# Other column counts for the two dense expert stages of a PEER layer: 168 and 168 become 144 and 192

### Which function is being tuned?

```python
def peer_ffn(h, wq, keys, u_tab, v_tab):
    def chunk(ht):
        q = (ht @ wq).reshape(t, PEER_HEADS, 2, PEER_DK)
        sa = jnp.einsum('thd,hnd->thn', q[:, :, 0], keys[0])
        sb = jnp.einsum('thd,hnd->thn', q[:, :, 1], keys[1])
        va, ia = lax.top_k(sa, PEER_TOPK)
        vb, ib = lax.top_k(sb, PEER_TOPK)
...
        top, pos = lax.top_k(cand, PEER_TOPK)
        eidx = jnp.take_along_axis(cidx, pos, axis=-1)
        g = jax.nn.softmax(top, axis=-1)
        u = u_tab[eidx]
        v = v_tab[eidx]
        a = jax.nn.gelu(jnp.einsum('thkd,td->thk', u, ht))
        return jnp.einsum('thk,thkd->td', g * a, v)
```

### Which lines change?

The dense up stage gets 144 columns (`DU`), the dense down stage 192 (`DV`); the row tokens are 144 to 255 in the up direction and 192 to 255 in the down direction, in groups of 16, 32, 32 and 32. Tokens 144 to 191 have up row passes, and their gated products (one value for each picked expert) are scattered: a small matmul moves them into the gate row `gT`, the one-hot spread places them in X without a dense product, and the down stage treats them as columns. There are 112 up and 64 down passes (88 and 88 before). 92 passes run before the down stage (100 before), so 20 up passes and all 64 down passes run beside it. There are 48 spreads (42 before). The first two row groups' h lie in the memory of the cut weights, which the up stage does not use. The one-hots of the twelve new spreads are made by VectorE and GpSimd alone.

```diff
-ND = 168
-LAST_ROWS = 8
-LAST_PARTS = 128 // LAST_ROWS
+DU = 144
+DV = 192
+GROUPS = ((144, 16), (160, 32), (192, 32), (224, 32))
...
+    with nc.sbuf_tensor("w_hi_rows", [128, NHL * CUT], F32) as w_rows:
+        pass
...
-    DEEP = (128 * ND, OFF_HN, OFF_HN + 1024, OFF_GB + 1024)
+    DEEP = (OFF_HN, OFF_HN + 1024, OFF_GB + 1024, 24576)
...
-    passes = [("u", p) for p in range(N_ROWS)] + [("v", p) for p in range(N_ROWS)]
+    passes = [("u", p) for p in range(N_ROWS)]
+    passes += [("v", p) for g in DOWN for p in range(ROW_FIRST[g], ROW_FIRST[g + 1])]
...
-    N_PASS, N_FIRST, N_BETWEEN, N_LATE, N_ONES = len(passes), 16, 23, 100, 3
+    N_PASS, N_FIRST, N_BETWEEN, N_LATE, N_ONES = len(passes), 16, 23, 92, 3
...
     def one_hot_by(s, k):
 
+        if s >= DU // 4:
+            return "pool" if k in (1, 2) else "vector"
...
-        n_spread = ND // 4
+        n_spread = DV // 4
...
+                    if s in scatter:
+                        yield "scatter", scatter[s]
...
-                ins = mm(pb(j % 2, 2, ND)[:, m, :], w[:, k, :], src[:, k, 0:ND], k == 0, k == 7)
+                ins = mm(pb(j % 2, 2, DU)[:, m, :], w[:, k, :], src[:, k, 0:DU], k == 0, k == 7)
...
+        def scatter(g):
+
+            first, n = GROUPS[g]
+            bank[6].take(e, "scatter", g)
+            e.wait_ge(*rows_v["wide", g])
+            mm(pb(6, 512)[:, 0:n], row_wide, part_sum[n], True, True).then_inc(*mm_done("scatter", g))
...
-                            mm(pb(k, 2, ND), h[:, cols], both_parts[:, m, :, 0:ND], first, False)
-                            ins = mm(pb(k, 2, ND)[:, 0, :], l[:, cols], hi[:, m, 0:ND], False, False)
+                            mm(pb(k, 2, DV), h[:, cols], both_parts[:, m, :, 0:DV], first, False)
+                            ins = mm(pb(k, 2, DV)[:, 0, :], l[:, cols], hi[:, m, 0:DV], False, False)
...
+            e.wait_ge(*bent["rows", g])
+            tt(row_a[:, own], row_a[:, own], row_g[:, own], ALU.mult).then_inc(*rows_v("gated", g))
...
+            e.wait_ge(*mm_done["scatter", g])
+            e.tensor_copy(gT[:, first:first + n], pb(6, 512)[:, 0:n]).then_inc(bank[6].sem, 1)
...
         def empty_gates(s, cols):
+            if s >= DU // 4:
+                return
...
+                if s >= DU // 4:
+                    bk = 2 + s % 4
+                    e.wait_ge(*mm_done["spread", s])
+                    copy(X[:, :, 4 * s:4 * s + 4], pb(bk, 4, 128).rearrange("p t b -> p b t")).then_inc(bank[bk].sem, 1)
```

More of the change, by code:

```diff
@@ L529, in s5_turns @@
         return V(20480, 2, n)[:, :, o:o + 512]
-    X = V(0, 128, ND)
+    X = V(0, 128, DV)
     hT5 = V(20480, 8, 256)
     QP, SCO = 28672, 24576
-    hU = V(SCO, 8, ND)
-    row_h = [V(SCO + 2048, 1024), V(SCO + 3072, 1024), V(22528, 1024), V(23552, 1024)]
+    hU = V(SCO, 8, DU)
+    N_GROUPS = len(GROUPS)
+    DOWN = [g for g in range(N_GROUPS) if GROUPS[g][0] >= DV]
+    SHARED = [g for g in range(N_GROUPS) if GROUPS[g][0] < DV]
+    DOWN = [g for g in DOWN if GROUPS[g][1] == 32] + [g for g in DOWN if GROUPS[g][1] < 32]
@@ new lines, in build_in @@
+    part_sum = {32: sm("i32"), 16: sm("bones")[:, 8:24], 8: sm("bones")[:, 40:48]}
+    PART_AT = (12288, 8192, 11264)
+    part_h = {g: V(PART_AT[i], 8, 128) for i, g in enumerate(SMALL)}
+    part_pick = {g: V(9728 + 128 * i, 128) for i, g in enumerate(SMALL)}
+    part_bank = {g: (7, 5, 4)[i] for i, g in enumerate(SMALL)}
+    H_ORDER = [g for g in range(N_GROUPS) if GROUPS[g][1] == 32] + SMALL
+    N_H = 2 * N_GROUPS
+    N_H_FIRST = 6
+    passes = [("u", p) for p in range(N_ROWS)]
+    passes += [("v", p) for g in DOWN for p in range(ROW_FIRST[g], ROW_FIRST[g + 1])]
@@ L559, in row_slot @@
+    SUMS_AT = {g: sum(GROUPS[f][1] for f in DOWN if GROUPS[f][0] < GROUPS[g][0]) for g in DOWN}
+    ROW_SUMS = {}
+    for g in DOWN[:-1]:
+        ROW_SUMS[min(62, 4 + 64 * (last_pass("v", g) + 1 - N_LATE) // (N_PASS - N_LATE)), 0] = g
+    row_bank = (6, 7, 2, 3, 4, 5, 6, 7, 2, 3)
     def row_slot(g):
@@ L626, in spread_steps @@
                 if late is not None:
-                    yield "late", late, 4 * emptied
+                    yield "late", late, min(4 * emptied, DU)
                     known += 1
@@ L640, in spread_steps @@
         assert row == N_LATE and emptied == n_spread
-        yield "late", late, ND
+        yield "late", late, DU
     def sync_program(e):
@@ L649, in sync_program @@
                 e.wait_ge(x_in[1], 16)
[L650 to L656, removed]
+            if first_v <= i < first_v + len(ONES_AT):
+                e.wait_ge(*mm_done["spread", DV // 4 - len(ONES_AT) + i - first_v])
             if before is not None and before >= 0 and plan[before][0] == "peer_u":
@@ L1209, in pick @@
                 if t == 1:
[L1210 to L1214, removed]
+                    e.wait_ge(parts_in, 16)
+                    for g in SMALL:
+                        bank[part_bank[g]].take(e, "parts", g)
+                        mm(pb(part_bank[g], 384), part_pick[g], V(SEL2 + 512, 384), True, True).then_inc(*mm_done("parts", g))
                 yield
@@ L1239, in rows_of_h, with rows_of @@
             e.wait_ge(*bank[7]["norm", 5])
-            for n in range(4):
-                bk, first, half = row_bank[n], 192 + 32 * (n // 2), n % 2
+            rows_of(range(N_H_FIRST))
+        def rows_of(ns):
+            for n in ns:
+                g, bk, half = H_ORDER[n // 2], row_bank[n], n % 2
+                first, tokens = GROUPS[g]
+                if tokens < 32:
+                    e.wait_ge(*copied["part input"])
                 bank[bk].take(e, "rows", n)
                 for k in range(4):
+                    if tokens < 32:
+                        ins = mm(pb(bk, 4, 128)[:, k, :], part_h[g][:, 4 * half + k, :], ident, True, True)
+                        continue
                     for sg in range(4):
@@ L2110, in pick @@
                     if t == 0 and which == 0 and q == 0:
-                        e.wait_ge(*mm_done["parts"])
+                        for g in SMALL:
+                            e.wait_ge(*mm_done["parts", g])
                         e.wait_ge(*pick_v["rows"])
@@ L2159, in row_indices @@
         def row_indices():
-            for g in range(2):
-                old, s = slice(64 + 32 * g, 96 + 32 * g), slice(32 * g, 32 * g + 32)
+            for g in range(N_GROUPS):
+                if g in SMALL:
+                    continue
+                first = GROUPS[g][0] - 128
+                old, s = slice(first, first + 32), slice(ROW_FIRST[g], ROW_FIRST[g + 1])
                 for sg in range(4):
@@ L2174, in row_indices @@
[L2174 to L2190, removed]
+                    ins = e.tensor_copy(row_g[new, s], RIA[2][old, cols])
@@ new lines, in row_indices @@
+            own, three = {}, {}
+            for i, g in enumerate(SMALL):
+                n, parts = GROUPS[g][1], 128 // GROUPS[g][1]
+                own[g] = V((OFF_HN + 512, 9216, OFF_HN)[i], 3, parts, n)
+                three[g] = V((OFF_HN + 896, 9600, OFF_HN + 384)[i], 3, n)
+                e.wait_ge(*mm_done["parts", g])
+                tt(own[g], pb(part_bank[g], 3, parts, n), B(part_own[n].unsqueeze(1).unsqueeze(3), [128, 3, parts, n]),
+                   ALU.mult).then_inc(bank[part_bank[g]].sem, 1)
@@ new lines, in row_indices @@
+            for g in SMALL:
+                e.wait_ge(*bank[part_bank[g]]["parts", g])
+                e.tensor_reduce(three[g], own[g].rearrange("p m a b -> p m b a"), AX.X,
+                                ALU.add).then_inc(*pick_v("parts", g))
+            for g in SMALL:
+                s = slice(ROW_FIRST[g], ROW_FIRST[g + 1])
+                e.wait_ge(*pick_v["parts", g])
+                stt(row_a[:, s], three[g][:, 1, :], 128.0, three[g][:, 0, :], ALU.mult, ALU.add)
+                ins = e.tensor_copy(row_g[:, s], three[g][:, 2, :])
@@ L2198, in row_pass @@
             if n == 0:
-                for k in range(8):
+                for k in range(N_H):
                     e.wait_ge(*bank[row_bank[k]]["rows", k])
@@ L2325, in vector_program @@
                 one_hot(*a)
+            elif what == "scatter":
+                scatter(*a)
             elif what == "row":
@@ L3057, in scalar_program @@
         for h in range(2):
-            ins = copy(hU[:, 4 * h:4 * h + 4, :], hT5[:, 4 * h:4 * h + 4, 0:ND])
+            ins = copy(hU[:, 4 * h:4 * h + 4, :], hT5[:, 4 * h:4 * h + 4, 0:DU])
         ins.then_inc(*copied("u input"))
         waiting = []
-        after_products = {nth["u", ROW_FIRST[g + 1] - 1] + 2: g for g in range(4)}
+        after_products = {last_pass("u", g) + 2: g for g in range(N_GROUPS)}
+        for n in range(N_BETWEEN):
+            if n in after_products:
+                row_gelu(after_products[n])
         def ready(j):
             if j == 0:
-                e.wait_ge(*gated["spread", ND // 4 - 1])
+                e.wait_ge(*gated["spread", DU // 4 - 1])
```

(15 more changed lines are left out.)

138 lines of the change are left out of this document (71 added, 67 removed).

### What does the profiler show before the change?

One profiled execution on the slowest core, in us unless ns is written; L12 is line 12 of the kernel. 1 busy time (PEld: TensorE's weight loads), 2 busy tenths in 40 slices (PEclk: granted clock), 3 DMA queues, 4 the chain that ended last, 5 costly groups with the idle time before them and its releaser, 6 DMA issues.

```text
span 1407.7 us, 28155 instructions
## 1 busy us (share of the span) xinstructions
PE 1377.9 (98%) x10837; PEld 1282.2 (91%) x10837; DVE 1136.7 (81%) x2313; ACT 772.1 (55%) x1574; POOL 475.7 (34%) x436
## 2 busy tenths in 40 slices
PE   9899999998999999999999999999999999999998
PEld 7678998877889998888889999999999999999998
DVE  5776996787768889977567899577777799999997
ACT  6875886853356455577564301243333366666665
POOL 7800001000200000001100023588887577568671
PEclk9999999999999999999999999999999999999999
DMA  8305554652369899943344589999999999999994
GB/s 271 97 16 184 172 174 143 194 179 76 120 216 341 308 323 345 314 162 110 116 140 137 169 325 363 374 384 377 374 384 380 401 401 394 400 372 397 394 383 156
DMA packets 102579, 371.78 MB, mean 264 GB/s; under 512 B 11424, under 2 KB 11568, under 8 KB 102320
## 3 DMA queue, kind: packets, MB, share of 16 engines
q1 hardware_dynamic: 68096, 245.71, 49.6%
q0 software_dynamic: 26576, 97.02, 18.1%
q10 hardware_dynamic: 7776, 27.27, 5.4%
HBM read 368.90 MB, written 1.05 MB: 263 GB/s over the span
## 4 chain that ended last, share of the span: by engine, by line
PE 85%; DVE 6%; DMA 4%; ACT 3%; issue 1%; POOL 1%; DVEq 0%; ACTq 0%
PE ps L672 83%; DVE arena L1427 2%; DMA arena<-in_u_rows,arena 2%; DMA arena<-in_peer_u 2%; DVE w_lo L1427 2%; ACT arena L2354 1%; ACT w_hi L2357 1%; PE ps L890 1%; POOL arena L3274 1%; POOL arena L3285 1%; PE ps L1017 0%; ACT arena L2357 0%; DVE arena L2210 0%; PE ps L847 0%; DVE arena L1559 0%
## 5 line engine op out<-in xcount | busy, mean ns | idle before, releaser
L2357 ACT ACTIVATE w_hi<-arena 128x512 fp32r<-128x512 f32 x680 | 422.0, 626 | 268.1 <-PE ps L672 258.6
L1427 DVE TENSOR_TENSOR w_lo<-arena,w_hi 128x512 fp32r<-128x512 f32 x680 | 454.0, 689 | 131.8 <-ACT w_hi L2357 128.8
L672 PE MATMUL ps<-act_hi_lo,w_hi 128*128 128x256 f32 (+1 forms) x2496 | 547.8, 313 | 3.5 <-DVE w_lo L1427 2.1
L672 PE MATMUL ps<-arena 128*128 128x168 f32 (+7 forms) x4798 | 469.5, 279 | 12.1 <-issue 3.4
L672 PEld LDWEIGHTS ps<-arena 128*128 128x128 f32 (+3 forms) x4798 | 441.0, 165 | 35.8 <-issue 16.3
L672 PE MATMUL ps<-act_hi_lo,w_lo 128*128 128x168 f32 (+1 forms) x1760 | 456.6, 260 | 0.1
L672 PEld LDWEIGHTS ps<-act_hi_lo,w_hi 128*128 128x128 f32 x2496 | 422.0, 190 | 9.0 <-issue 4.5
L672 PEld LDWEIGHTS ps<-act_hi_lo,w_lo 128*128 128x128 f32 x1760 | 337.4, 192 | 0.2 <-issue 0.2
L672 PE MATMUL ps<-w_hi,act_hi_lo 128*128 128x512 f32 (+2 forms) x960 | 300.5, 388 | 7.6 <-DVE w_lo L1427 3.2
L3274 POOL DMA_INDIRECT arena<-in_v_rows,arena x88 | 197.3, 2242 | 97.9 <-DVE arena L1433 92.8
L672 PEld LDWEIGHTS ps<-w_hi,act_hi_lo 128*128 128x128 f32 x960 | 179.3, 188 | 48.8 <-issue 9.7
(11 more groups left out here) (106 smaller groups left out, 723.3 us busy)
## 6 DMA issues: line engine op xcount, KB each, us to landing
arena<-in_w_ff SPq DMA_DIRECT2D x128, 512.0 KB, 4.2
arena<-in_peer_u SPq DMA_DIRECT2D x128, 512.0 KB, 6.4
arena<-in_peer_v SPq DMA_DIRECT2D x128, 512.0 KB, 6.3
arena<-in_w_ada ACTq DMA_DIRECT2D x48, 512.0 KB, 6.4
arena<-in_w_glu SPq DMA_DIRECT2D x16, 512.0 KB, 4.4
arena<-in_peer_wq SPq DMA_DIRECT2D x16, 512.0 KB, 3.6
arena<-in_w_in SPq DMA_DIRECT2D x12, 512.0 KB, 5.5
arena<-in_w_conv SPq DMA_DIRECT2D x12, 512.0 KB, 4.3
```

The source lines that it names most:

```text
L672: return e.matmul(o, l, r, start=start, stop=stop)
L1427: return e.tensor_tensor(o, a, b, op)
L2357: return e.activation(o, a, ACT.Copy)
```

### How fast was the old version?

| what | value |
|---|---|
| time, median of three runs | 1418.06 us (1413.27 to 1424.66) |
| profiled execution, own time | 1409.76 us |
| its span in the profile | 1407.7 us |
| TensorE busy | 1377.9 us (98%) |
| VectorE busy | 1136.7 us (81%) |
| ScalarE busy | 772.1 us (55%) |
| GpSimd busy | 475.7 us (34%) |
| TensorE's share of the chain that ended last | 85% |
| bytes moved | 371.78 MB, 264 GB/s on average |

### What happened to the run time?

New time over old: 1.0089, so slower.

The changed kernel takes 1429.04 us (median of 5 runs, 1427.87 to 1433.99) against 1418.06, a ratio of 1.0089 with a 95% interval of 1.0055 to 1.0123. It was timed a second time beside the experiments: 1425.80 against 1410.59, 1.0105 [1.0066, 1.0145]. So it is about 1% slower. Ratios are taken over the fast runs of both kernels, so they differ a little from the quotient of the two medians. The first profiled execution of the changed kernel, shown here, took 1433.99 us, the longest of its runs, and that of before 1409.76, less than its five timed runs here (1413.27 at the least); the second profile of the changed kernel (1424.56 us, from the second timing) is given beside it where the difference matters.

A forecast was written before the change was run, and what follows sets the result against it. The prediction took TensorE, full in both stages, the nearly full transfer queues, and VectorE, full in the down stage, as bounds. Up -15 us and down +17 us sum to about none: 1419 us, range 1402 to 1437.

The forecast's parts named there:

- The down stage, forecast at +17 us: Down stage: 1,024 matmul pairs cost TensorE 20 to 31 us more, less 3 for fewer sums; larger counts, about 17.
- VectorE's extra work beside it: Down stage: 84 late passes in place of 76 and 64 wider cuts, about 14 us on full VectorE, beside TensorE.
- the wide one: Down stage: the pair's matmul with 384 columns in place of 336, forecast to take 20 ns more.
- the narrow one: Down stage: the pair's matmul with 192 columns in place of 168, forecast to take perhaps 10 ns more.
- The up stage, forecast at -15 us: Up stage: of 25 to 35 us left of TensorE's saving after the extra spread steps, only 15 counted as gained.
- full transfer queues: Up stage: units after the early third need weights and rows faster from full queues; eight fewer passes relieve about 11 us.
- the selection on VectorE, which does not shorten: Up stage: the early units, about a third, run beside VectorE's selection of experts, so their saving is not counted.
- The sum: Whole kernel: -15 us up and +17 us down, about none; 1419 us, chance of the same 0.44.
- the slow end of the range: Whole kernel: up to 1437 us, chance of slower 0.30; no mechanism given.

### Why was the prediction right, and which step of it was not?

The main cause of the measured outcome, 1429.04 us against 1418.06, has two parts. The down stage became 14 to 15 us longer, since TensorE is full there and its matmuls got more columns. The up stage, which should have paid for that, became no shorter: 2 us longer in a run near the median and 9 us in the longest, both against the one profile of the kernel before, which ran 8 us below its median of 1418.06, so that the parts add up to more than the 11 us between the medians. In the up stage GpSimd, already busy 89% of the time between 960 and 1045 us, got 15 more one-hots (78 in place of 63) in the same queue that issues the gathers, and could not go faster with TensorE. With 30 of the one-hots moved to ScalarE and VectorE and nothing else altered the kernel took 1414.39 us, 1.0005 of the kernel before.

- **The down stage, forecast at +17 us (TensorE longer, VectorE's extra work beside it): right.** It lasted 296.6 us in one profile and 294.9 in another, against 281.2. A pair of matmuls takes 283 ns where it took 265, 17 more. The prediction had 20 ns for the wide one and perhaps 10 for the narrow one, without a row for either; the starts of the matmuls between 1150 and 1350 us put about 9 on each (on average 188 ns from a wide to a narrow one, then 197, and 80 from a narrow to a wide one, then 88). VectorE, forecast to run beside it, did: with 72 or 84 late passes the stage lasts 296.5 us. With 92 it lasts 306.7: there one gather, whose issue took GpSimd 12.16 us, held VectorE and through it TensorE.
- **The up stage, forecast at -15 us: this step failed.** The forecast counted TensorE, VectorE and the transfers, and did not count GpSimd, although the row it rested on had GpSimd at 44.74 of 50 us busy. TensorE's work did shrink (23 us less busy up to the down stage, where 25 to 35 were forecast), but it waited 37.0 us in place of 4.8. Of these, 10.4 are waits on up units, which belong to the selection, two points below. Followed back, the chain of waits between 940 and 1045 us was TensorE alone before, and is after the change 59% GpSimd (38.0% one-hots, 20.8% gather issues) and 32% gathers in flight, with no TensorE.
- **The reason given for the small up gain, full transfer queues: wrong as a ceiling.** The changed kernel moved 357 GB/s between 960 and 1045 us, the one with 30 one-hots moved off GpSimd 385 and the one with all 78 moved 394, with the same bytes to gather. With gathers of a quarter of the bytes the kernel took 1418.22 us: it gains nearly as much, at 243 GB/s, and its gathers land after 4.9 us and not 8.1. Read together, both are links of one loop of four slots: issue by GpSimd, landing, pass on VectorE, next issue.
- **The other reason, the selection on VectorE, which does not shorten: right.** The picked experts were handed over at 881.0 us before and 881.6 after. With 30 one-hots off GpSimd and eight up buffers in place of four, TensorE's waits on up units went (from 10.3 us to 1.0) and one wait of 13.0 us for the selection's end took their place; the time stayed, 1412.48 us.
- **The scatter of the row products** into the gate row was not the main cause: without it the kernel took 1425.80 us, 1.0076 of the kernel before, where the changed kernel has 1.0089 and, timed again, 1.0105.
- **Putting off 20 up passes** was worth it: with 12 of them put back, and 30 one-hots off GpSimd, the kernel took 1436.90 us, 22 more than with the 30 one-hots off alone.

The sum was forecast as none, 1419 us, and came out at +11 (and +15 when timed again), towards the slow end of the range (1402 to 1437). The prediction names no mechanism for that end, so that the time fell inside is luck in part: the width of the range covered a limit that was not counted. With GpSimd relieved the profile has -11 us in the up stage and +15 in the down stage, the forecast's sum to a few us, and 1414.39 us is what was measured. The kernel before with its own 21 one-hots moved stayed at 1410.54 us against 1410.59, so the loss is the change's and not an old one.

The Trainium skill's "GPSIMD Engine Reference", section "4.1 Engine selection", bears on the missed step: it advises VectorE for elementwise work and puts one-input operations on GpSimd at roughly the line rate. The first half agrees with what was measured here; the second does not show for an operation as short as the one-hot, as the next but one section tells. The Trainium skill's "SBUF — State Buffer", section "Who interferes with whom", says that a VectorE instruction with two SBUF inputs contends with a GpSimd instruction that reads SBUF. The trace of the changed kernel agrees: its 78 one-hots took from 0.78 to 3.17 us, 0.80 on average where VectorE had nothing under way at their start and 2.04 where it was in a row pass (both inputs in SBUF); no run left the row passes out to separate it further.

What stays open is why the changed kernel's up stage varied: its down stage began at 1129.0 us in one profile and at 1121.2 in another, with GpSimd and the gathers at the head of the chain in both.

### What carries over to other kernels?

When work moves from one engine to helpers, count every queue that the helpers share, also one with a low share over the whole span: before the change GpSimd was busy 34% of the span and 44.74 of 50 us in the stage that mattered. Where an engine issues gathers in a loop of few slots, other work in its queue makes them late: here a gather lands 8 us after its issue, and each one-hot ahead of it put that off by up to 3 us. Price such work from rows of the stage in which it will run: the same one-hot cost GpSimd 0.80 us beside an idle VectorE and 2.04 beside a row pass. And a stage that is full on one engine may be nearly full on another, as here: a gain on the first is only had if the second has room, which a control with the second engine relieved shows in one run.

### What did the runs show of the hardware that was not expected?

The same one-hot (128 x 128 fp32, compare with one scalar and multiply with another) took 1462 ns on GpSimd and 358 ns on VectorE in the changed kernel between 881 and 1045 us, four times as long; before, GpSimd took 1419:

```profile
L3363 POOL TENSOR_SCALAR arena<-arena 128x128 f32<-128x128 f32 x50 | 72.9, 1462 | 3.2 <-DVE arena L2166 1.9
L3350 POOL DMA_INDIRECT arena<-in_u_rows,arena x54 | 63.7, 1179 | 27.2 <-DVE arena L2267 19.0 <-issue 8.2
```

```profile
L1467 DVE TENSOR_SCALAR arena<-arena 128x128 f32<-128x128 f32 x36 | 12.8, 358 | 0.0
```

So 78 of them would cost VectorE an estimated 28 us, as much as 19 cost GpSimd.

Much of that price goes with what VectorE does beside it. Of the 78 one-hots in the changed kernel's first profile, the 22 that began while VectorE had nothing under way took 0.78 to 0.83 us (0.80 on average), the 25 that began during a row pass 0.88 to 3.17 us (2.04). From their starts to the next instruction's it is 0.95 and 2.26 us (medians), so this isn't only a matter of recorded ends. The issues of the 96 gathers up to 1130 us show the same: 39 took 0.94 to 1.01 us (0.97) beside an idle VectorE, 25 took 0.94 to 1.95 us (1.54) beside a row pass. The row passes hardly pay for it: 1.25 us on average where GpSimd was busy at their start, 1.22 where not. Two one-hots beside VectorE's wait for rows, and two beside a row pass and a product, first on GpSimd, then on VectorE:

```profile
1020.21 1.59 POOL L3363 TENSOR_SCALAR arena<-arena 128x128 f32<-128x128 f32 x2
1009.02 4.19 POOL L3363 TENSOR_SCALAR arena<-arena 128x128 f32<-128x128 f32 x2
```

```profile
1021.55 1.23 DVE L2267 SCALAR_TENSOR_TENSOR arena<-arena 128x1024 f32<-128x1024 f32 x1 [2.51 <-DMA arena<-in_u_rows,arena]
1008.97 1.22 DVE L2267 SCALAR_TENSOR_TENSOR arena<-arena 128x1024 f32<-128x1024 f32 x1
1010.11 0.69 DVE L1464 TENSOR_TENSOR arena<-arena 128x512 f32<-128x512 f32 x1
```

So GpSimd's instructions grow longer beside VectorE's row passes, and work for it can't be priced from undisturbed ones. In the two kernels with 84 passes before the down stage one gather's issue took 12.16 us beside a VectorE without a gap, and ended 0.8 us after VectorE had stopped; no run shows why that one, and not its neighbours of up to 2.82 us.

A few us of waiting cost TensorE more than the wait. After 4.0 us without a matmul the granted clock was 0.50, the level of 1.2 GHz, for the next 4.5 us (stretches of the changed kernel; the columns as above):

```profile
1055.50:1059.50 4.00, 0.00 (x0) 0.01 (x1) 3.03 (x7) 0.00 (x0) 0.94 (x1) 0.93 1.02 417
1059.50:1064.00 4.50, 4.48 (x19) 4.50 (x20) 3.86 (x10) 0.25 (x1) 3.35 (x3) 0.50 0.48 189
```

In this way the waits of the up stage carry on behind themselves, and the down stage of the changed kernel, which began after several waits, had a clock of 0.52 between 1130.5 and 1134 us.
